# Another order of VectorE's operand splits ahead of the first gate and up pair, and five additions of squares on VectorE instead of GpSimd

### What does this kernel compute?

```python
def _rmsnorm(x, g):
    xf = x.astype(jnp.float32)
    y = xf * lax.rsqrt(jnp.mean(xf * xf, axis=-1, keepdims=True) + EPS)
    return (y * g.astype(jnp.float32)).astype(x.dtype)

def _swiglu(h, wg, wu, wd):
    return (jax.nn.silu(h @ wg) * (h @ wu)) @ wd
...
        h = h + o            # o ends with the product by w_out
        h = h + _swiglu(_rmsnorm(h, norm_ffn[l]), ffn_w_gate[l], ffn_w_up[l], ffn_w_down[l])
```

### What does the change do?

In the second half's list of VectorE steps, t3 moves ahead of "low b21", and "low t3", until now GpSimd's, becomes a step of VectorE behind it. VectorE's four additions of the first half (w, c22, c12, c21) are spread between these steps. The five additions of squares of the second half's feature tiles 1 to 5 (128x576 each) move from GpSimd to VectorE; GpSimd keeps the splits of the projection's weights and the low parts of t2 and t3 of the first half and of b11 of the second.

```diff
     STEP_LISTS = [
         ("b11", "b12", "t1", "low b11", "b22", "t2", "low t1", "b21", "t4", "low b21", "t3", "low b22", "low t4"),
-        ("b21", "b11", "b12", "t1", "b22", "t2", "low t1", "t4", "low t2", "low b21", "t3", "low b22", "low t4")]
+        ("b21", "b11", "b12", "t1", "b22", "t2", "low t1", "t4", "low t2", "t3", "low b21", "low t3", "low b22",
+         "low t4")]
...
-    LOW_LISTS = [("t2", "t3"), ("b11", "t3")]
+    LOW_LISTS = [("t2", "t3"), ("b11",)]
...
-                def gather_squares(m):
-
-                    pool.wait_ge(squared, DK + m + 1)
-                    pool.wait_ge(gathered, DK + m)
-                    pool.tensor_tensor(gather, gather, squares, ALU.add).then_inc(gathered, 1)
-
-                split_go(DK + 2)
-                for m in range(1, 6):
+                for m in range(6):
                     split_go(DK + 2 + m)
-                    gather_squares(m)
...
                 for m in range(DK - 2):
+                    if m:
+                        gather_squares(1, m - 1)
                     for g in range(2):
...
-                    if m == 0:
-                        gather_squares(1, m)
+                gather_squares(1, DK - 3)
                 add_out(GO_DONE[1, DK - 2, 0] - 1)
...
-                for step in STEP_LISTS[1][5:11]:
+                for step in STEP_LISTS[1][5:9]:
                     token_step(1, step)
-                for name in ("w", "c22", "c12", "c21"):
+                add(0, 0, "w")
+                for step in STEP_LISTS[1][9:12]:
+                    token_step(1, step)
+                for name in ("c22", "c12"):
                     add(0, 0, name)
-                for step in STEP_LISTS[1][11:]:
-                    token_step(1, step)
+                token_step(1, STEP_LISTS[1][12])
+                add(0, 0, "c21")
+                token_step(1, STEP_LISTS[1][13])
```

### What did one profiled run look like?

How to read it: one execution, slowest core, us unless ns; L and a number is a source line. 1 busy time by engine, 2 the same in 40 slices (tenths; PEclk the granted TensorE clock), 3 DMA queues, 4 the chain that set the end, 5 groups by cost and what they waited for, 6 DMA issues and landing times. The chain is left out here.

```text
span 2883.2 us, 49578 instructions
## 1 busy us (share of the span) xinstructions
PE 2796.4 (97%) x19842; PEld 2635.4 (91%) x19842; DVE 1341.0 (47%) x2443; ACT 1021.8 (35%) x1965; POOL 1029.8 (36%) x677
## 2 busy tenths in 40 slices
PE   6999998999999999999999999998999999999999
PEld 4988886989999999999988888877999999999998
DVE  6233434685555553112344344444875556552122
ACT  4444444442322233112244444444432232232123
POOL 2122121754444447343402121104644444456420
PEclk8999999999999999999999999999999999999999
DMA  5213123632222226131423344336422222244211
GB/s 174 85 67 92 59 65 122 215 99 70 69 74 84 73 62 234 53 105 37 145 79 118 107 121 127 102 107 218 134 85 82 73 69 73 81 139 166 93 39 66
DMA packets 341012, 292.95 MB, mean 102 GB/s; under 512 B 24033, under 2 KB 306673, under 8 KB 340273
## 3 DMA queue, kind: packets, MB, share of 16 engines
q1 hardware_dynamic: 339968, 289.40, 31.8%
q10 hardware_dynamic: 816, 0.39, 0.0%
HBM read 220.74 MB, written 91.01 MB: 108 GB/s over the span
## 5 line engine op out<-in xcount | busy, mean ns | idle before, releaser
L90 PE MATMUL f_ps<-f_x_hi,f_w_hi 128*128 128x288 f32 (+3 forms) x2904 | 901.9, 311 | 9.3 <-POOL f_x_lo L894 5.9
L91 PE MATMUL f_ps<-f_x_hi,f_w_lo 128*128 128x288 f32 (+3 forms) x2904 | 898.9, 310 | 0.0
L92 PE MATMUL f_ps<-f_x_lo,f_w_hi 128*128 128x288 f32 (+3 forms) x2904 | 896.9, 309 | 0.0
L90 PEld LDWEIGHTS f_ps<-f_x_hi,f_w_hi 128*128 128x128 f32 x2904 | 547.0, 188 | 13.2 <-POOL f_x_lo L894 6.4
L92 PEld LDWEIGHTS f_ps<-f_x_lo,f_w_hi 128*128 128x128 f32 x2904 | 549.0, 189 | 1.9
L91 PEld LDWEIGHTS f_ps<-f_x_hi,f_w_lo 128*128 128x128 f32 x2904 | 547.8, 189 | 2.0
L883 POOL TENSOR_TENSOR f_w_lo<-f_w_whole,f_w_hi 128x512 fp32r<-128x512 f32 x136 | 193.0, 1427 | 391.6 <-DVE f_w_whole L1376 172.3
L1554 DVE TENSOR_TENSOR res<-res,f_ps 128x384 f32<-128x384 f32 (+2 forms) x192 | 106.4, 554 | 424.7 <-PE f_ps L92 415.1
L1399 DVE TENSOR_TENSOR res<-f_ps,res 128x288 f32<-128x288 f32 x308 | 140.3, 458 | 208.7 <-PE f_ps L92 199.2
L1399 DVE TENSOR_TENSOR f<-f_ps,f 128x288 f32<-128x288 f32 x308 | 139.9, 457 | 159.8 <-PE f_ps L92 150.3
L90 PE MATMUL f_ps<-f_x_hi 128*128 128x288 f32 (+2 forms) x584 | 181.0, 310 | 11.3 <-DVE f_x_lo L1442 11.3
(11 more groups left out here) (340 smaller groups left out, 5727.8 us busy)
## 6 DMA issues: line engine op xcount, KB each, us to landing
first_operands<-hid_rows SPq DMA_DIRECT2D x44, 576.0 KB, 5.8
f_raw<-in_ffn_w_down SPq DMA_DIRECT2D x48, 384.0 KB, 3.5
hid_rows<-f SPq DMA_DIRECT2D x44, 288.0 KB, 2.1
hid_rows<-res SPq DMA_DIRECT2D x44, 288.0 KB, 2.1
mix_w_stage<-in_gla_w_in SPq DMA_DIRECT2D x24, 512.0 KB, 3.8
f_raw<-in_ffn_w_gate SPq DMA_DIRECT2D x22, 512.0 KB, 3.9
f_raw<-in_ffn_w_up SPq DMA_DIRECT2D x22, 512.0 KB, 5.2
res<-in_ffn_w_gate SPq DMA_DIRECT2D x22, 512.0 KB, 3.9
```

The lines of the kernel that those rows point to most:

```text
L90: pe.matmul(out, w_hi, x_hi, start=first, stop=False)
L91: pe.matmul(out, w_lo, x_hi, start=False, stop=False)
L92: return pe.matmul(out, w_hi, x_lo, start=False, stop=last)
```

### What were the times without the change?

| what | value |
|---|---|
| median of 3 runs | 2883.6 us (2880.89 to 2885.82) |
| the profiled execution: its time, its span | 2884.93 us, 2883.2 us |
| busy share of the span: TensorE, VectorE, ScalarE, GpSimd | 97%, 47%, 35%, 36% |
| mean granted TensorE clock | 0.987 |
| second feed-forward layer, last products of the projection up to the second pair | about 2055 to 2115 us of the span |
| the same stretch of the first feed-forward layer | about 578 to 640 us |

### What was predicted before the run?

TensorE, busy for 97% of the span, was taken as the bound, so only its waits around the first pair could be won. 1.3 + 0.3, about 1.6 us a layer, 3.2 us for both, gave 2880.4 us, range 2876.5 to 2884.5.

### Did it help?

The edit hardly moved the run time (+0.19%).

The changed kernel takes 2890.78 us (median of 21 runs, 2882.62 to 2894.52) where the kernel before takes 2883.45 us in the same comparison (21 runs, 2880.23 to 2888.26). The ratio is 1.0019 with a 95% interval of 1.0013 to 1.0025: slower by some 5.5 us (3.7 to 7.2); the two medians lie 7.3 us apart. The profiled execution took 2890.78 us with a span of 2889.1 us; the shares of busy time are as before within one point.

The account below looks back on a forecast made before the run.

Parts of the forecast that it names:

- find room on VectorE: Norm's squares: the five additions moved from GpSimd fit on VectorE, as TensorE waits for none of it there.
- the norm's last squares 1.3 us sooner: Norm's sums, each feed-forward layer: GpSimd's shorter list ends the small addition earlier; about 1.3 of TensorE's 1.4 us wait go.
- The other term: Second half's splits on VectorE, up to the second pair's third weight: list ends about 0.3 us sooner in each layer.
- the 3.2 us that the last two splits lose beside GpSimd: End of VectorE's split list: last two splits take 5.87 us beside GpSimd's, 2.63 us alone; half the loss stays.
- way to a slower time: t3 ahead of low b21: TensorE waits over 2 us for third weight, clock falls; about 2885 us; chance of slower 0.08.

### Why was the prediction wrong?

The prediction was 2880.4 us, a little faster; measured were 2890.78 us against 2883.45 us, ratio 1.0019 (1.0013 to 1.0025).

**The step that failed** is that the moved additions "find room on VectorE", and that GpSimd's shorter list would end earlier and so bring the norm's last squares 1.3 us sooner in each layer. The list did not end earlier: in the second layer of the changed kernel GpSimd waited 6.89 and 3.44 us for weights that ScalarE rounds, began its low parts of the first half's t2 and t3 only 1.0 us sooner, and ended them 0.4 us later than before. The trace of before already showed GpSimd slowing VectorE at that place (a small addition took 2.38 us, 0.45 us elsewhere), but the prediction did not ask what would run beside the moved additions. The fifth, now VectorE's and ahead of the last projection blocks in VectorE's order, took 3.22 us beside GpSimd's low part of t2 instead of 0.75 us. TensorE's wait for the last squares grew from 1.8 and 1.4 us (first and second layer) to 3.5 us in both.

**The main cause** of the slower time is this collision: with GpSimd's two low parts held back until VectorE's additions were done, and nothing else altered, the kernel took 2879.05 us instead of 2890.78 us (ratio to the kernel before 0.9988 instead of 1.0019), and the wait vanished. With the fifth addition alone back on GpSimd it took 2879.15 us. Moving the additions alone, with the old order of splits, made the kernel slower by a ratio of 1.0021 (1.0013 to 1.003).

**The loss is larger than the wait.** VectorE takes four reciprocals for the norm; counted from the first, the fourth, which the second half's operands need, comes 6.0 us late in the second layer. The longer wait is 3.5 - 1.4 = 2.1 us. A new wait for the low part of the last projection weight is 0.8 us: ScalarE rounds this weight behind an operand that VectorE now combines 1.6 us later than before, and GpSimd splits it after that. The clock is the rest: from TensorE's sum of the squares to the third reciprocal 2.8 us instead of 1.75, from there to the fourth 9.6 instead of 7.8, together 2.9 us, with a granted clock of 0.50 (1.2 GHz) for some 6 us. The three make 5.8 us. The first layer lost 4.8 us in the same way: 1.7 us of longer wait, 1.4 us for the weight and 1.5 us at the lower clock make 4.6 of it. The prediction named a lower clock as its way to a slower time, but behind another wait.

**The other term was right in sign and too small.** VectorE's list of splits behind the fourth reciprocal was put at 0.3 us shorter in each layer; the stretch from that reciprocal to the third weight of the second pair became 2.1 and 1.8 us shorter. With the order alone changed, the kernel ran at 0.9985 of the time of before (0.9976 to 0.9994). The estimate let half of the 3.2 us that the last two splits lose beside GpSimd stay; 0.4 us stayed, since the one split that GpSimd still has there held up only one of them, and by no more than that.

**The feared way to a slower time did not come.** TensorE does wait 1.05 us for the low part of b21, as was feared, but 1.15 us and not over 2 us for the second pair's third weight, and the granted clock is 1.00 from 2090 to 2120 us.

**Without that collision the move still won nothing that the times show.** With GpSimd's low parts held back, the fourth reciprocal came 53.8 and 53.3 us after the first, as before, and the kernel took 2879.05 us, like the 2879.06 us with the order alone changed: TensorE's wait for the late split of the last projection weight (1.6 and 1.1 us) took the place of the wait that had gone. Here a second collision, which that kernel kept, is the likely reason: the second moved addition took 2.96 us beside the split of an earlier weight (2.95 us in the changed kernel) instead of 0.75 us, and delays all that VectorE does behind it. That this makes the last weight late, and what the move is worth with both collisions gone, is not shown.

### What carries over to other kernels?

When work moves off GpSimd, ask what GpSimd does in its place and which VectorE instruction runs beside that; a moved instruction is to be priced at its length beside the new neighbour, not alone. A small addition ahead of the instruction that others wait for delays them all: here the fifth moved addition was 2.5 us longer, and with a late weight and a lower clock on top the fourth reciprocal came 4.8 and 6.0 us late. Two changes handed in together should be timed apart where both act on one stretch: here one won some 4 us and the other lost some 6 us when each was made alone.

### What did the runs show of the hardware?

In these traces VectorE's float32 additions and subtractions with both inputs in SBUF and those of GpSimd take turns by whole instructions. GpSimd's split of the second pair's first weight, started at 2105.11, ends 1.15 us after the end of VectorE's low t3 (2105.90), and VectorE's low b22, started at 2106.55, ends 1.2 us after that split (2107.05). The blocked instruction is shown as busy for the whole time, not as waiting. An addition with one input in PSUM (0.44 us) is not held at all. The Trainium skill, page "SBUF — State Buffer", section "Who interferes with whom", says that a VectorE instruction with two SBUF inputs contends with a GpSimd instruction that reads SBUF, that one with at most one SBUF input, outside the two-port modes, does not, and that the port pair which the two engines share is an exclusive lock. The trace agrees by 3.22 against 0.75 us, by the unchanged 0.44 us, and by the turns above.

The same wait of 3.5 us was followed by a granted clock of 0.50 in three of four stretches (both layers after the change, the second layer with the squares alone) and by 1.00 in the fourth (the first layer with the squares alone). In the two layers after the change the lower clock cost 1.5 and 2.9 us. This is perhaps part of why the changed kernel's runs spread from 2882.62 to 2894.52 us: the seven up to 2885.66 us had a mean granted clock of 0.988 to 0.990, the others of 0.984 to 0.987, but only one of them was profiled.
